# Seven block products in place of eight in units 4 to 21 of a feed-forward input, with the operand sums on GpSimd

## Time and profile before

| what | value |
|---|---|
| time before | 2302.1 us, median of 3 (2301.75 to 2306.84) |
| the profiled execution | 2300.5 us, span 2298.7 us |
| granted TensorE clock, mean | 0.963 |
| busy TensorE, VectorE, ScalarE, GpSimd | 2017.2, 967.9, 731.6, 96.9 us |
| DMA | 592.40 MB, mean 258 GB/s |

### The profile page before, as it was taken

How to read it: one execution, slowest core, us unless ns; L and a number is a source line. 1 busy time by engine, 2 the same in 40 slices (tenths; PEclk the granted TensorE clock), 3 DMA queues, 4 the chain that set the end, 5 groups by cost and what they waited for, 6 DMA issues and landing times.

```text
span 2298.7 us, 33319 instructions
## 1 busy us (share of the span) xinstructions
PE 2017.2 (88%) x14205; PEld 1385.9 (60%) x14205; DVE 967.9 (42%) x1659; ACT 731.6 (32%) x1263; POOL 96.9 (4%) x116
## 2 busy tenths in 40 slices
PE   6999899999999999999999999876776687777777
PEld 4897667888787887999897585322222232222223
DVE  4446845343424237665575566333222132212222
ACT  4333435223414236554454332211111111111112
POOL 0010110000001011000110010000000000000000
PEclk9999999999999999999999999989989899988989
DMA  6316553221235324444560279999999999999997
GB/s 280 147 37 253 223 226 126 90 110 51 79 109 210 110 84 161 172 173 151 181 226 10 93 308 397 427 428 428 427 428 428 427 428 427 427 428 428 428 427 317
DMA packets 48435, 592.40 MB, mean 258 GB/s; under 512 B 6042, under 2 KB 6997, under 8 KB 12448
## 3 DMA queue, kind: packets, MB, share of 16 engines
q1 hardware_dynamic: 44704, 580.21, 61.9%
q0 software_dynamic: 3152, 9.00, 1.2%
q10 hardware_dynamic: 432, 1.06, 0.1%
HBM read 589.19 MB, written 1.05 MB: 257 GB/s over the span
## 4 chain that ended last, share of the span: by engine, by line
PE 52%; DMA 22%; DVE 7%; ACT 5%; issue 2%; POOL 0%; DVEq 0%; ACTq 0%; POOLq 0%
DMA s_ring<-in_w_up 11%; PE bank L762 10%; PE bank L764 10%; PE bank L763 10%; DMA s_arena<-in_w_up 6%; PE bank L1600 5%; PE bank L1548 4%; DMA s_xT<-in_w_up 3%; DMA s_hT<-in_w_up 3%; DVE s_ring_r L2557 2%; ACT s_arena_r L1811 2%; ACT s_arena L1811 2%; PE bank L1606 1%; PE bank L1325 1%; PE bank L1537 1%
## 5 line engine op out<-in xcount | busy, mean ns | idle before, releaser
L762 PE MATMUL bank<-s_arena_r 128*128 128x256 f32 (+2 forms) x1858 | 603.8, 325 | 8.6 <-DVE s_hT_r L2562 3.9
L764 PE MATMUL bank<-s_arena_r,s_ring_r 128*128 128x256 f32 (+2 forms) x1514 | 499.9, 330 | 0.0
L1811 ACT ACTIVATE s_arena<-bank 128x512 f32<-128x512 f32 (+8 forms) x362 | 171.8, 479 | 914.0 <-PE bank L1548 329.7
L763 PE MATMUL bank<-s_hT_r,s_arena_r 128*128 128x512 f32 (+2 forms) x1200 | 399.3, 333 | 0.0
L762 PEld LDWEIGHTS bank<-s_arena_r 128*128 128x128 f32 x1858 | 347.9, 187 | 46.1 <-issue 8.7
L2557 DVE TENSOR_TENSOR s_ring_r<-s_ring,s_arena_r 128x2048 fp32r<-128x2048 f32 (+3 forms) x120 | 249.0, 2085 | 273.9 <-ACT s_arena_r L1811 273.8
L764 PEld LDWEIGHTS bank<-s_arena_r,s_ring_r 128*128 128x128 f32 x1514 | 284.7, 188 | 29.0
L1548 PE MATMUL bank<-s_ring,s_arena 128*32 128x512 f32 x928 | 228.3, 689 | 57.5 <-DMA s_arena<-in_w_up 20.2
L1811 ACT ACTIVATE s_arena_r<-s_ring 128x2048 fp32r<-128x2048 f32 (+3 forms) x120 | 206.1, 1730 | 129.7 <-PE bank L764 123.5
L763 PEld LDWEIGHTS bank<-s_hT_r,s_arena_r 128*128 128x128 f32 x1200 | 225.3, 188 | 24.2 <-issue 0.5
L1811 ACT ACTIVATE s_arena<-s_arena 128x512 f32<-128x512 f32 (+8 forms) x232 | 121.9, 552 | 182.1 <-DVE s_arena L2550 96.1
(11 more groups left out here) (427 smaller groups left out, 2623.7 us busy)
## 6 DMA issues: line engine op xcount, KB each, us to landing
s_ring<-in_slabs SPq DMA_DIRECT2D x68, 2048.0 KB, 8.6
s_ring<-in_w_gate SPq DMA_DIRECT2D x32, 2048.0 KB, 33.3
s_ring<-in_w_up SPq DMA_DIRECT2D x31, 2048.0 KB, 31.2
s_ring<-in_w_down SPq DMA_DIRECT2D x30, 2048.0 KB, 30.3
s_arena<-in_w_up SPq DMA_DIRECT2D x16, 2048.0 KB, 31.2
s_arena<-in_w_gate SPq DMA_DIRECT2D x15, 2048.0 KB, 34.7
s_arena<-in_w_down SPq DMA_DIRECT2D x15, 2048.0 KB, 30.4
s_ring<-in_slabs SPq DMA_DIRECT2D x16, 1408.0 KB, 6.1
```

Of the source, the lines that this page charges most:

```text
L762: mm(out, w_hi_, x_hi_, start=start, stop=False, skip_group_check=skip)
L763: mm(out, w_hi_, x_lo_, start=False, stop=False, skip_group_check=skip)
L764: return mm(out, w_lo_, x_hi_, start=False, stop=stop, skip_group_check=skip)
L1811: return act.activation(out, in_, func, **kw)
```

```diff
--- before.py
+++ after.py
...
+PLAIN_N, FAST_N = 3, FC - 4
+FAST = range(PLAIN_N, PLAIN_N + FAST_N)
+PARTS = 7 * FAST_N + 1
+
+
+def part_of(i, k):
+
+    if k == 2:
+        return min(7 * (i - PLAIN_N + 1) + 2, PARTS - 1)
+    return 7 * (i - PLAIN_N) + k
...
+        def block_of(i, row, k):
+
+            return halves_of(place[in_slab(0, i // 2)], i % 2)[:, 4 * k:4 * k + 4, row, :]
+
+        def part_source(n):
+
+            if n == PARTS - 1:
+                return block_of(FAST[-1], 1, 1), None
+            u, k = n // 7, n % 7
+            i = PLAIN_N + u
+            if k in (0, 3):
+                return block_of(i, 0, k // 3), None
+            if k == 2:
+                return block_of(i - 1, 1, 1), None
+            made = 4 + 4 * u + {1: 1, 4: 2, 5: 3, 6: 4}[k]
+            return {1: s_first, 4: s_second}.get(k, part_raw[n % 6]), made
+
...
+            def first_terms():
+
+                pool.wait_ge(S["ada_mm"], ADA_AT[ADA_SCAN + 1])
+                pool.wait_ge(S["h_hi"], H_AT[1] + DC)
+                hi = h_hi.bitcast(F32)
+                pool.tensor_tensor(T_RAW[0], quarter(hi, 0, 1), quarter(hi, 0, 0), ALU.subtract).then_inc(S["sum_part"], 1)
+                pool.tensor_tensor(T_RAW[2], quarter(hi, 1, 1), quarter(hi, 0, 1), ALU.subtract).then_inc(S["sum_part"], 1)
+                pool.wait_ge(S["dve_part"], 1)
+                pool.tensor_tensor(T_RAW[1], quarter(hi, 1, 1), T_RAW[0], ALU.subtract).then_inc(S["sum_part"], 1)
+                pool.wait_ge(S["dve_part"], 3)
+                pool.tensor_tensor(T_RAW[3], quarter(hi, 1, 0), T_RAW[1], ALU.subtract).then_inc(S["sum_part"], 1)
...
+            def weight_sums(i):
+                u = i - PLAIN_N
+                n, made = 7 * u, 4 + 4 * u
...
+                if u:
+                    pool.wait_ge(S["dve_part"], 8 + n - 7 + 2)
+                pool.tensor_tensor(s_first, block_of(i, 1, 0), block_of(i, 1, 1), ALU.add).then_inc(S["sum_part"], 1)
+                if u:
+                    pool.wait_ge(S["dve_part"], 8 + n - 7 + 5)
+                pool.wait_ge(S["sum_part"], made + 1)
+                pool.tensor_tensor(s_second, s_first, block_of(i, 0, 0), ALU.subtract).then_inc(S["sum_part"], 1)
+                free_name, free_at = place_free(n + 5)
+                pool.wait_ge(S[free_name], free_at)
+                pool.wait_ge(S["sum_part"], made + 2)
+                pool.tensor_tensor(part_raw[(n + 5) % 6], block_of(i, 0, 1), s_second, ALU.subtract).then_inc(S["sum_part"], 1)
+                free_name, free_at = place_free(n + 6)
+                pool.wait_ge(S[free_name], free_at)
+                pool.tensor_tensor(part_raw[(n + 6) % 6], block_of(i, 0, 0), block_of(i, 1, 0), ALU.subtract).then_inc(S["sum_part"], 1)
+
+            first_terms()
+            for i in FAST:
+                weight_sums(i)
...
+            def part(bank, n, x_hi, x_lo, start):
+
+                pe.wait_ge(S["dve_part"], 8 + n + 1)
+                for c in range(4):
+                    last = split_mm(bank, part_hi[n % 6][:, c, :], part_lo[n % 6][:, c, :], x_hi[:, c, :], x_lo[:, c, :], start and c == 0, c == 3, True)
+                return last
+
+            def closing_part(i):
+                pe.wait_ge(S["part_done"], 3 * (i - PLAIN_N) + 3)
+                part(sums(i)[0], part_of(i, 2), T_HI[3], T_LO[3], False).then_inc(S["pe_part"], 1)
+
+            def fast_unit(i):
+                u = i - PLAIN_N
+                n = 7 * u
+                x, y, z = sums(i)
+                pe.wait_ge(S["ffn_act"], i - 1)
+                part(x, n, quarter(h_hi, 0, 0), quarter(hT_r, 0, 0), True).then_inc(S["pe_part"], 1)
+                part(y, n + 1, T_HI[0], T_LO[0], True).then_inc(S["pe_part"], 1 if u else 2)
+                if u:
+                    closing_part(i - 1)
+                part(z, n + 3, quarter(h_hi, 1, 0), quarter(hT_r, 1, 0), True).then_inc(S["pe_part"], 1)
+                pe.wait_ge(S["part_in"], 3 * u + 1)
+                part(x, n + 4, T_HI[1], T_LO[1], False).then_inc(S["pe_part"], 1)
+                pe.wait_ge(S["part_in"], 3 * u + 2)
+                part(y, n + 5, quarter(h_hi, 1, 1), quarter(hT_r, 1, 1), False).then_inc(S["pe_part"], 1)
+                pe.wait_ge(S["part_in"], 3 * u + 3)
+                part(x, n + 6, T_HI[2], T_LO[2], False).then_inc(S["pe_part"], 1)
+
...
             def ffn(l, T, norm):
                 for i in range(FC):
                     if i == 3:
                         gap_turn(ADA_SCAN + 2 * l)
+                    if l == 0 and i in FAST:
+                        fast_unit(i)
+                        continue
...
+            def term_rounded(k, done):
+                act.wait_ge(S["dve_part"], done)
+                A(T_HI[k], T_RAW[k], ACT.Copy).then_inc(S["act_part"], 1)
+
+            def part_rounded(n):
+                src, made = part_source(n)
+                if made:
+                    act.wait_ge(S["sum_part"], made)
...
+                free_name, free_at = place_free(n)
+                act.wait_ge(S[free_name], free_at)
+                A(part_hi[n % 6], src, ACT.Copy).then_inc(S["act_part"], 2 if n == 1 else 1)
...
+            def fast_ffn():
+                tables(ACT.Silu)
+                for i in range(PLAIN_N):
+                    if i == 0:
+                        ffn_w_in_hi(0, 2)
+                    if i == 2:
+                        part_rounded(0)
+                        part_rounded(1)
+                    act.wait_ge(S["ffn_in_mm"], 2 * i + 1)
+                    gate_mid(i, pb[2 * i % 6][:, :])
+                    gate_silu(i)
+                    if i == 0:
+                        term_rounded(0, 1)
+                        term_rounded(2, 2)
+                    if i == 1:
+                        term_rounded(1, 3)
+                        term_rounded(3, 4)
+                    if i == 2:
+                        part_rounded(3)
+                        part_rounded(4)
+                for i in FAST:
+                    u = i - PLAIN_N
+                    x, y, z = sums(i)
+                    for k in range(7):
+                        if k == 0 and u:
+                            act.wait_ge(S["part_done"], 3 * u - 1)
+                            gate_mid(i - 1, f_act[:, i - 1, :])
+                        if k == 1:
+                            act.wait_ge(S["pe_part"], 7 * u + 1)
+                            A(u_1, x, ACT.Copy).then_inc(S["part_in"], 1)
+                        if k == 2:
+                            act.wait_ge(S["pe_part"], 7 * u + 2)
+                            if u:
+                                act.wait_ge(S["part_done"], 3 * u)
+                            A(u_5, y, ACT.Copy).then_inc(S["part_in"], 1)
+                        if k == 3 and u:
+                            gate_silu(i - 1)
+                        if k == 5:
...
+                        n = parts_at(u, k)
+                        if n is not None:
+                            part_rounded(n)
...
+            def term_differences():
+
+                dve.wait_ge(S["ada_mm"], ADA_AT[ADA_SCAN + 1])
+                dve.wait_ge(S["h_lo"], H_AT[1] + DC)
+                lo = hT_r[:, :, :].bitcast(F32)
+                step(TTn(T_TMP[0], quarter(lo, 0, 1), quarter(lo, 0, 0), ALU.subtract))
+                step(TTn(T_TMP[2], quarter(lo, 1, 1), quarter(lo, 0, 1), ALU.subtract))
+                for n, k in enumerate((0, 2)):
+                    dve.wait_ge(S["sum_part"], n + 1)
+                    TTn(T_RAW[k], T_RAW[k], T_TMP[k], ALU.add).then_inc(S["dve_part"], 1)
+
...
+            def term_rest(n, k):
+                dve.wait_ge(S["act_part"], n + 1)
+                dve.wait_ge(S["sum_part"], 4)
+                TTn(T_LO[k], T_RAW[k], T_HI[k].bitcast(F32), ALU.subtract).then_inc(S["dve_part"], 1)
+
+            def part_rest(n):
+                dve.wait_ge(S["act_part"], 4 + n + 1)
+                TTn(part_lo[n % 6], part_source(n)[0], part_hi[n % 6].bitcast(F32), ALU.subtract).then_inc(S["dve_part"], 2 if n == 1 else 1)
+
+            def closing_sum(i):
+                u = i - PLAIN_N
+                dve.wait_ge(S["pe_part"], 7 * u + 7)
+                dve.wait_ge(S["part_in"], 3 * u + 2)
+                if u:
+                    dve.wait_ge(S["ffn_act"], i)
+                TTn(u_7, u_5, sums(i)[0], ALU.add).then_inc(S["part_done"], 1)
+
+            def gated_product(i):
+                dve.wait_ge(S["ffn_silu"], i + 1)
+                dve.wait_ge(S["pe_part"], part_of(i, 2) + 1)
+                TTn(f_act[:, i, 0:NT], f_t1[:, i % 4, 0:NT], sums(i)[0], ALU.mult)
+                TTn(f_act[:, i, NT:TT], f_t1[:, i % 4, NT:TT], u_7, ALU.mult).then_inc(S["ffn_act"], 1)
...
+            def fast_ffn():
+
+                for i in range(PLAIN_N):
+                    if i == 0:
+                        ffn_w_in_lo(0, 2)
+                    if i == 2:
+                        term_rest(3, 3)
+                        part_rest(0)
```

(216 more changed lines are left out.)

50 lines of the change are left out of this document (28 added, 22 removed).

## The result

The kernel with seven products took 2318.4 us (2312.6 to 2320.6, four runs) beside 2303.2 us before: the ratio is 1.006, interval [1.0037, 1.0082]. It is slower, by about 15 us. The profiled execution, the fastest of the four, took 2312.6 us with a span of 2310.7 us, 12.0 longer than before.

A forecast was written before the change was run, and what follows sets the result against it. The prediction took TensorE to bound the stage, with VectorE's waits holding the changed unit at 10.7 us. Its terms: 2302 - 6 (units) + 12 (stall) + 2 (last unit) = 2310 us; it predicted 2312 us, 2291 to 2334.

The forecast's parts named there:

- a wait ahead of the last unit: At the last unit of the changed stage: forecast to add 2 us.
- the term for the units: In the 18 units: each put at 10.7 us, a gain of 18 x 0.3 = 6 us.
- The gain of TensorE: TensorE's matmuls in the 18 units: 11.0 us per unit becomes 9.7, giving back at most 24 us.
- The stall at the start: Ahead of the first part: token sums behind the first gated product on VectorE make TensorE wait 12 us.
- VectorE in the units: Per unit: 8.3 us of VectorE operations, each waiting for ScalarE, GpSimd or TensorE, put the unit at 10.7 us.
- the rival in the forecast: In the units: VectorE's 6.3 us and GpSimd's 5.2 take turns; unit 11.5 us or more, time near 2326; chance 0.4.
- The strongest case for the other side: Whole stage: six buffers hide every wait, units run at 9.8 us, the stall is 8 us, time ends at 2290.

## Why the prediction came out right, with one cause put in the wrong place

The kernel got slower, 2303.2 to 2318.4 us, where 2312 was forecast. The main cause: most of the gain of seven products was lost to VectorE and GpSimd taking turns (a unit went from 11.16 us to 10.93, and to 9.89 with GpSimd's sums cut to a quarter), and the token sums at the start then cost a stall of 13.0 us that nothing paid for. In the profiled stage, +12.8 us: -3.6 from the 18 units (197.3 us against 18 x 11.16 = 200.9), +13.0 from the stall, +1.9 from a wait ahead of the last unit, and +1.5 from the half clock after that wait (24 matmuls of 512 columns took 7.2 us, and 5.7 where the clock stayed up). That sums to 12.8. The forecast had -6, +12 and +2 for the first three and nothing for the clock. That the total came so near is in part luck: the term for the units rests on a reason that the runs refuted.

The gain of TensorE. Forecast: a unit falls from 11.0 to 9.7 us, 24 us in all. With GpSimd's sums cut to a quarter of their width the unit took 9.89 us, against 11.16 before, so TensorE's own gain is 18 x 1.27 = 23 us. This step held. With both costs taken away, GpSimd's sums narrow and the token sums left out, the kernel ran in 2282.2 us, 19.4 faster than the kernel before beside it.

The stall at the start. Forecast: the token sums stand behind the first gated product in VectorE's order, TensorE waits 12 us. Measured: 13.0 us, once. VectorE has ten operations of 1024 elements there, not the eight that were counted, and three of them took 2.3 us instead of 1.2 because GpSimd was at work. With the token sums left out the kernel took 2300.1 us and the stage 16.4 us less. The step held; what it left out is the clock. After the wait, matmuls ran at half clock for some 4.5 us; what that cost here is not shown, since VectorE was full from 397.5 us on.

VectorE in the units. Forecast: 10.7 us per unit, because each operation waits its turn for another engine in a fixed order; the rival in the forecast, that VectorE's two-operand work and GpSimd's sums take turns, got a chance of 0.4 and 11.5 us. The number (10.93) was near, the reason was wrong: this is the step that failed. With the sums cut to a quarter and every wait kept, the unit fell to 9.89 us and VectorE had idle time; with full sums that no part was made from it stayed at 10.93. The page "SBUF — State Buffer" of the Trainium skill (Who interferes with whom) says that a VectorE instruction with two SBUF inputs and a GpSimd instruction that reads SBUF hold each other up: the one that starts second waits for the whole of the first. The trace agrees: in a unit's four collisions each engine's operation ends a fixed time after the other's, 0.54 to 0.55 us for VectorE and 1.14 to 1.16 for GpSimd.

The size of the rival was off as well. 11.5 us added all of GpSimd's 5.2 us to the 6.3 of VectorE's subtractions and taps, as if each met the other. But GpSimd waits 4.3 us per unit for a free buffer, and only four of VectorE's two-operand operations meet a sum: two subtractions of 0.68 become 1.45, the taps of 0.75 become 1.77 and 1.66. That is 3.5 us; the other 7.4 of the 10.9 are VectorE's own work (less than the 8.3 forecast, because one operation starts before the last has ended: subtractions of 0.68 us stand 0.6 apart). Without the 3.5 VectorE would have some 2.5 us to spare in a unit of 9.9, an estimate from these figures; with the sums at a quarter it still idled 24.5 of 160 us.

The strongest case for the other side, units at 9.8 us with a stall of 8, would have needed GpSimd's sums to run beside VectorE's operations at no cost.

## What to carry to other kernels

Work moved to GpSimd is not free where VectorE is near its limit: count the time of GpSimd's sums in SBUF against VectorE's operations with two SBUF operands, and see whether the two fit one after the other in the time that TensorE leaves. An operand that is needed once at the start belongs ahead of the other work in its engine's order; a saving of 1.3 us per unit needs ten units to pay for a stall of 13. Compare durations of the same shape in two traces: an engine that takes turns with another looks busy, not idle.

## What the runs showed of the hardware that was not expected

The granted clock falls during the stall and is still low after it. Windows of the kernel after: TensorE busy, load, VectorE, ScalarE, GpSimd, then the clock.

```profile
388.00:390.00 2.00, 0.00 (x0) 0.00 (x0) 1.42 (x1) 0.00 (x0) 1.92 (x3) 0.78 0.00 0
...
400.00:402.00 2.00, 2.00 (x11) 2.00 (x11) 1.30 (x3) 1.78 (x4) 0.73 (x1) 0.50 0.00 0
402.00:404.00 2.00, 2.00 (x16) 2.00 (x15) 2.00 (x2) 1.83 (x5) 2.00 (x2) 0.81 0.00 0
404.00:406.00 2.00, 1.89 (x17) 1.72 (x16) 2.00 (x3) 1.55 (x3) 1.37 (x2) 1.00 0.00 0
...
598.00:600.00 2.00, 2.00 (x6) 1.53 (x5) 1.09 (x2) 2.00 (x2) 0.00 (x0) 0.50 0.00 0
```

TensorE stopped at 385.3, the clock went to 0.50 (1.2 of 2.4 GHz) between 388 and 390, and came back between 402 and 404, after TensorE had worked again since 398.3. What this cost cannot be read from the kernel after, where VectorE was full. With GpSimd's sums at a quarter, where TensorE sets the pace, it can be read: after a wait of 10.5 us at the start the 1500 matmuls of the units took 179.5 us, and 176.9 with the token sums and so that wait left out. A wait of 10.5 us there cost 13.1.

A short wait can do it as well. TensorE waited 1.9 us ahead of the last unit, and the clock was then 0.50 for some 3.4 us (598 to 600 above).

The 24 matmuls from 596.02 on took 7.2 us. The same wait, 1.8 to 1.9 us long, stands in all five changed kernels: the clock fell after it in three (the kernel after, the one with the sums that nobody rounds, and the one with both costs away) and stayed at 1.00 in the two with only one cost taken away, where the 24 matmuls took 5.7 us. Why it differs is open.

And taking turns has a price in both directions: the sums themselves went from 1.29 to between 1.49 and 1.74 us.
